# The end of an encoder kernel: the last expert's rows written over the normed output instead of summed into it

### What is the reference?

```python
def reference(...):
    ...
        h = _rmsnorm(x, norm_ffn[l])
        x = x + _expert_choice_moe(h, w_router[l], w_gate[l], w_up[l], w_down[l])
    return _rmsnorm(x, norm_final)

def _expert_choice_moe(h, w_router, w_gate, w_up, w_down):
    ...
    gate, idx = lax.top_k(jnp.swapaxes(affinity, 1, 2), capacity)      # capacity 128
    xg = jax.vmap(lambda hb, ib: hb[ib])(h, idx)
    act = silu(xg @ w_gate) * (xg @ w_up)                              # per expert
    y = (act @ w_down) * gate[..., None]
    return zeros.at[idx].add(y)

def _rmsnorm(x, gain):
    return x * lax.rsqrt(jnp.mean(x * x, axis=-1, keepdims=True) + NORM_EPS) * gain
```

### Which lines change?

The row tiles of `x_mid` are normed and stored without the last expert's rows. Tiles 0 and 1 are loaded, together with the gain row, during the last expert's units (into `store`, free since the choice of tokens, and a new tile), squared, normed between two weight splits, and so done inside the expert. Tiles 2 to 7 are loaded into freed raw buffers as before; ScalarE begins their squares when its last split is over. GpSimd gathers the 128 rows of `x_mid` that the last expert chose into `xg` during the expert; after the last matmul VectorE adds the weighted result to them in one instruction, ScalarE squares that ninth tile, and VectorE norms tiles 4 to 7 and then these rows. Once all eight stores have landed, GpSimd writes the 128 rows over the output with an indirect DMA, and waits for it. The 0/1 matrix and the matmuls with it (`put_row`, `sum_row`) go away. A Sqrt with no use of its result stands after one of ScalarE's last splits.

```diff
...
         weight_now = sb("weight_now", [P, 1])
         token_now = sb("token_now", [P, 1], U32)
         token_next = sb("token_next", [P, 1], U32)
-        own_token = sb("own_token", [P, 1])
-        stat = sb("stat", [P, 5, NT])
+        stat = sb("stat", [P, 5, NT + 1])
+        early_sb = sb("early", [P, D])
+        squares = sb("squares", [P, D])
         idle = sb("idle", [P, 2])
+        act_idle = sb("act_idle", [P, 1])
         pool_idle = sb("pool_idle", [P, 2])
         gate_ps = psum("gate_ps", [P, 2, 512])
         up_ps = psum("up_ps", [P, 2, 512])
...
         turn = [psum(f"turn{b}", [P, 4, P]) for b in range(2)]
         LAST = EXPERTS - 1
-        X_RAW = [(UNITS - RAW + m) % RAW for m in range(NT // 2)]
-        gain_row = raw[(UNITS - RAW + NT // 2) % RAW][:, 0:D]
-        places = raw[(UNITS - RAW + NT // 2) % RAW][:, D:D + P]
-        own_row = part[(UNITS - 4) % PARTS][0][:, 0:SEQ]
...
+        X_RAW = [None] + [(UNITS - RAW + m) % RAW for m in range(NT // 2 - 1)]
+        gain_row = y_sb
+        early = [store, early_sb]
+        EARLY = len(early)
+        OWN = NT
+        END_GROUPS = ((0, 2), (2, 4), (4, OWN + 1))
+        EARLY_IN = {8 + 2 * t: t for t in range(EARLY)}
+        SQUARE_AT = {12: 0, 14: 1}
+        MEAN_AT, SQRT_AT, ROOT_AT = 14, 16, 17
+        NORM_AT = {18: 0, 20: 1}
         def x_tile(t):
-            return raw[X_RAW[t // 2]][:, (t % 2) * D:(t % 2) * D + D]
+            return early[t][:] if t < EARLY else raw[X_RAW[t // 2]][:, (t % 2) * D:(t % 2) * D + D]
...
                     sp.wait_ge(w_split, UNITS * e + k + 1)
                     load(e + (k + RAW) // UNITS, (k + RAW) % UNITS)
+                    if last and k in EARLY_IN:
+                        t = EARLY_IN[k]
+                        if t == 0:
+                            sp.wait_ge(scattered, 16 * LAST)
+                            sp.dma_start(gain_row[:], norm_final.unsqueeze(0).to_broadcast([P, D])).then_inc(gain_in, 16)
+                        sp.dma_start(x_tile(t), x_mid[t * P:(t + 1) * P, :]).then_inc(x_in[t], 16)
+                if last:
+                    for m in range(1, NT // 2):
+                        sp.wait_ge(w_split, UNITS * LAST + UNITS - RAW + m)
+                        sp.dma_start(raw[X_RAW[m]][:].rearrange("p (c n) -> p c n", c=2),
+                                     x_mid[2 * m * P:2 * (m + 1) * P, :].rearrange("(c p) n -> p c n", p=P)
+                                     ).then_inc(x_in[EARLY + m - 1], 16)
             loop(sp, body)
-            sp.wait_ge(scattered, 16 * LAST)
-            for m in range(NT // 2):
-                sp.wait_ge(w_split, UNITS * LAST + UNITS - RAW + m + 1)
-                sp.dma_start(raw[X_RAW[m]][:].rearrange("p (c n) -> p c n", c=2),
...
             for t in range(NT):
                 sp.wait_ge(normed, t + 1)
                 sp.dma_start(out[0, t * P:(t + 1) * P, :], x_tile(t)).then_inc(out_stored, 16)
...
             def body(e, last):
                 if last:
+                    pool.wait_ge(x_turned, 2 * EXPERTS)
+                    pool.indirect_dma_start(xg[:], None, x_mid, bass.IndirectOffsetOnAxis(ap=token_next[:, 0:1], axis=0)
+                                            ).then_inc(gathered, 16)
                     return
                 pool.wait_ge(indices_next, e + 2)
                 pool.wait_ge(x_turned, 2 * e + 2)
...
             loop(pool, body)
+            pool.wait_ge(out_stored, 16 * NT)
+            pool.wait_ge(own_normed, 1)
+            pool.indirect_dma_start(out[0], bass.IndirectOffsetOnAxis(ap=token_next[:, 0:1], axis=0), xg[:], None
+                                    ).then_inc(own_placed, 16)
+            pool.wait_ge(own_placed, 16)
         @block.scalar
         def _(act):
             act.sem_inc(y_taken, 1)
...
                 split_high(0, k)
             for u in range(2):
                 x_part(0, u)
+            def square_rows(t):
+                if t < OWN:
+                    act.wait_ge(x_in[t if t < EARLY else EARLY + t // 2 - 1], 16)
+                else:
+                    act.wait_ge(own_added, 1)
+                if t:
+                    act.wait_ge(squared, t)
+                nc.scalar.activation(squares[:], x_tile(t) if t < OWN else xg[:], ACT.Square, accum_out=stat[:, 0, t:t + 1]
+                                     ).then_inc(squared, 1)
+            def root(g):
+                first, end = END_GROUPS[g]
+                act.wait_ge(meaned, g + 1)
+                nc.scalar.activation(stat[:, 1, first:end], stat[:, 3, first:end], ACT.Sqrt).then_inc(rooted, 1)
             def body(e, last):
                 for p in range(UNITS):
...
                         split_high(e, k)
                     elif not last:
                         split_high(e + 1, k - UNITS)
+                    if last and k in SQUARE_AT:
+                        square_rows(SQUARE_AT[k])
+                    if last and k == SQRT_AT:
+                        root(0)
+                    if last and k == UNITS - 2:
+                        nc.scalar.activation(act_idle[:], cst[:, C_EPS:C_EPS + 1], ACT.Sqrt)
+                if last:
+                    square_rows(2)
+                    square_rows(3)
+                    root(1)
+                    for t in range(4, OWN + 1):
+                        square_rows(t)
+                    root(2)
+                    return
                 act.wait_ge(unit_done, PARTS + UNITS * e + UNITS)
-                if last:
-                    for half in range(2):
-                        nc.scalar.activation(y_part[0][:, half * 512:half * 512 + 512], y_ps[:, half, :], ACT.Copy,
-                                             scale=weight[:, LAST:LAST + 1]).then_inc(y_high, 1)
...
                 act.wait_ge(y_free, e + 1)
                 act.wait_ge(indices_now, e + 1)
...
                                      scale=weight_now[:, 0:1]).then_inc(y_taken, 1)
             loop(act, body)
-            for n, t in enumerate(SQUARE_ORDER):
-                if t in IN_PSUM:
-                    act.wait_ge(row_summed, SUM_ORDER.index(t) + 1)
-                    src = IN_PSUM[t][:]
...
         @block.vector
         def _(dve):
...
                 split_low(0, k)
             for u in range(2):
                 x_part(0, u)
+            def mean_of_rows(g):
+                first, end = END_GROUPS[g]
+                dve.wait_ge(squared, end)
+                nc.vector.tensor_scalar(stat[:, 3, first:end], stat[:, 0, first:end], 1.0 / D, EPS, ALU.mult, ALU.add
+                                        ).then_inc(meaned, 1)
+            def root_of_rows(g):
+                at = slice(*END_GROUPS[g])
+                dve.wait_ge(rooted, g + 1)
+                inverse_root(nc, chain, stat[:, 2, at], stat[:, 1, at], stat[:, 3, at], stat[:, 4, at])
+            def norm_row(t):
+                if t == 0:
+                    dve.wait_ge(gain_in, 16)
+                nc.vector.scalar_tensor_tensor(out=x_tile(t), in0=x_tile(t), scalar=stat[:, 2, t:t + 1], in1=gain_row[:],
+                                               op0=ALU.mult, op1=ALU.mult).then_inc(normed, 1)
             def body(e, last):
                 for p in range(UNITS):
...
                         split_low(e, k)
                     elif not last:
                         split_low(e + 1, k - UNITS)
+                    if last and k == MEAN_AT:
+                        mean_of_rows(0)
+                    if last and k == ROOT_AT:
+                        root_of_rows(0)
+                    if last and k in NORM_AT:
+                        norm_row(NORM_AT[k])
                     if p == 6:
                         if last:
...
             loop(dve, body)
-            dve.wait_ge(unit_done, PARTS + UNITS * LAST + UNITS - 3)
-            dve.wait_ge(gain_in, 32)
-            for t in range(NT):
-                ins = nc.vector.tensor_scalar(own_row[:, t * P:(t + 1) * P], places, float(t * P - 1),
...
+            mean_of_rows(1)
             root_of_rows(1)
+            norm_row(2)
+            norm_row(3)
+            dve.wait_ge(gathered, 16 * EXPERTS + 16)
+            dve.wait_ge(unit_done, PARTS + UNITS * EXPERTS)
+            halves = xg[:].rearrange("p (h n) -> p h n", h=2)
+            nc.vector.scalar_tensor_tensor(out=halves, in0=y_ps[:], scalar=weight[:, LAST:LAST + 1], in1=halves,
+                                           op0=ALU.mult, op1=ALU.add).then_inc(own_added, 1)
+            mean_of_rows(2)
+            root_of_rows(2)
+            for t in range(4, NT):
+                norm_row(t)
+            nc.vector.scalar_tensor_tensor(out=xg[:], in0=xg[:], scalar=stat[:, 2, OWN:OWN + 1], in1=gain_row[:],
+                                           op0=ALU.mult, op1=ALU.mult).then_inc(own_normed, 1)
         @block.tensor
         def _(pe):
...
             loop(pe, body)
-            def put_row(t):
-                pe.wait_ge(x_in[t // 2], 16)
```

(60 more changed lines are left out.)

### Where does the old version spend its time?

The page is one execution under the profiler, slowest core; times in us unless marked ns, Lnnn a source line. Parts: engine busy times, 40 slices in busy tenths (PEclk is TensorE's granted clock), DMA queues, the critical chain, the costliest instruction groups (busy, mean ns, idle before and its releaser), DMA issues.

```text
span 2825.2 us, 36904 instructions
## 1 busy us (share of the span) xinstructions
PE 2732.6 (97%) x13578; PEld 2330.2 (82%) x13578; DVE 1916.7 (68%) x1923; ACT 1612.5 (57%) x1470; POOL 214.7 (8%) x230
## 2 busy tenths in 40 slices
PE   7999999999999999957999999999999999999997
PEld 6888887888878888845888888888888888888886
DVE  6523424454554324357888988898889889888986
ACT  6233333353433323325778777777777777777774
POOL 0011010100102111000000000000000000000000
PEclk8999999999999999978999999999999999999998
DMA  4123251521526442356999999999999999999995
GB/s 120 46 97 75 60 100 34 101 71 56 90 51 136 90 101 94 137 225 249 370 383 379 390 374 384 377 390 374 384 379 383 381 382 376 383 383 382 379 373 214
DMA packets 253604, 688.86 MB, mean 244 GB/s; under 512 B 18352, under 2 KB 75952, under 8 KB 253520
## 3 DMA queue, kind: packets, MB, share of 16 engines
q1 hardware_dynamic: 228816, 624.69, 59.3%
q0 software_dynamic: 24704, 63.00, 10.3%
HBM read 633.63 MB, written 54.00 MB: 243 GB/s over the span
## 4 chain that ended last, share of the span: by engine, by line
PE 53%; DVE 2%; DMA 0%; ACT 0%; issue 0%; DVEq 0%; POOLq 0%; ACTq 0%
PE e_gate_ps L2101 17%; PE e_up_ps L2101 17%; PE e_y_ps L2081 17%; PE e_turn L2057 1%; PE e_turn L2041 1%; DVE e_top_at L1923 0%; DVE e_top L1922 0%; DMA e_xg<-h_mid,e_token_next 0%; DVE e_raw L2016 0%; DVE e_silu L1925 0%; DVE e_act L1925 0%; DVE e_raw L2003 0%; ACT e_y L1897 0%; PE e_y_ps L2114 0%; PE e_gate_ps L2120 0%
## 5 line engine op out<-in xcount | busy, mean ns | idle before, releaser
L1911 DVE TENSOR_TENSOR e_part<-e_raw,e_part 128x2048 fp32r<-128x2048 f32 (+2 forms) x576 | 1196.6, 2110 | 181.2 <-ACT e_part L1839 180.0
L1839 ACT ACTIVATE e_part<-e_raw 128x2048 fp32r<-128x2048 f32 (+2 forms) x576 | 1009.2, 1773 | 313.3 <-PE e_y_ps L2081 171.1
L105 PE MATMUL m_proj<-m_hT,m_w_part 128*128 128x512 f32 (+1 forms) x2352 | 558.1, 395 | 4.9 <-DVE m_hT L864 3.1
L105 PEld LDWEIGHTS m_proj<-m_hT,m_w_part 128*128 128x128 f32 (+1 forms) x2352 | 437.0, 187 | 107.3 <-issue 9.0
L2081 PE MATMUL e_y_ps<-e_part,e_actT 128*128 128x512 f32 x2112 | 497.6, 392 | 0.0
L2101 PE MATMUL e_gate_ps<-e_part,e_xgT 128*128 128x512 f32 (+1 forms) x2304 | 495.8, 373 | 1.5 <-DVE e_xgT L1916 1.5
L2101 PE MATMUL e_up_ps<-e_part,e_xgT 128*128 128x512 f32 (+1 forms) x2304 | 489.0, 371 | 0.0
L2101 PEld LDWEIGHTS e_gate_ps<-e_part,e_xgT 128*128 128x128 f32 x2304 | 422.3, 188 | 62.6 <-issue 1.9
L2101 PEld LDWEIGHTS e_up_ps<-e_part,e_xgT 128*128 128x128 f32 x2304 | 421.6, 188 | 59.9
L2081 PEld LDWEIGHTS e_y_ps<-e_part,e_actT 128*128 128x128 f32 x2112 | 392.7, 188 | 79.3
L844 DVE TENSOR_TENSOR m_w_part<-m_w_raw,m_w_part 128x1024 fp32r<-128x1024 f32 (+1 forms) x93 | 112.2, 1211 | 147.0 <-ACT m_w_part L517 146.9
(11 more groups left out here) (276 smaller groups left out, 1861.0 us busy)
## 6 DMA issues: line engine op xcount, KB each, us to landing
e_raw<-in_w_down_dram SPq DMA_DIRECT2D x160, 1024.0 KB, 7.2
e_raw<-in_w_gate_dram SPq DMA_DIRECT2D x128, 1024.0 KB, 8.1
e_raw<-in_w_up_dram SPq DMA_DIRECT2D x128, 1024.0 KB, 8.8
e_raw<-in_w_gate_dram SPq DMA_DIRECT2D x64, 768.0 KB, 9.0
e_raw<-in_w_up_dram SPq DMA_DIRECT2D x64, 768.0 KB, 6.2
m_w_raw<-in_w_in_dram SPq DMA_DIRECT2D x64, 512.0 KB, 4.5
ret_sum<-m_stage POOLq DMA_DIRECT2D x64, 256.0 KB, 4.8
gla_sum<-m_stage POOLq DMA_DIRECT2D x64, 256.0 KB, 4.7
```

The lines of the kernel that those rows point to most:

```text
L105: last = nc.tensor.matmul(out, x_at(x[xi], kc), w_at(w[wi], kc), start=start and kc == 0 and (xi, wi) == (0, 0), stop=stop and kc == chunk ...
L1839: nc.scalar.activation(part[k % PARTS][0][:, 0:size(k)], raw[k % RAW][:, 0:size(k)], ACT.Copy).then_inc(w_high, 1)
L1911: nc.vector.tensor_tensor(part[k % PARTS][1][:, 0:size(k)], raw[k % RAW][:, 0:size(k)], part[k % PARTS][0][:, 0:size(k)], ALU.subtract).th ...
```

### What were the times without the change?

| | us |
|---|---|
| median of 3 runs (2826.24 to 2826.49) | 2826.47 |
| profiled execution, its own time | 2827.06 |
| profiled execution, its span in the trace | 2825.2 |
| TensorE busy | 2732.6 (97%) |
| VectorE busy | 1916.7 (68%) |
| ScalarE busy | 1612.5 (57%) |
| GpSimd busy | 214.7 (8%) |

### What happened to the run time?

The kernel needs nearly the same time, 0.18% less.

The changed kernel takes 2822.06 us (median of 18 runs, 2818.58 to 2824.89) against 2826.81 us for the kernel before, run beside it (18 runs, 2825.40 to 2830.09): ratio 0.9982, 95% interval 0.9975 to 0.9989. The gain is about 5 us where about 13 were forecast, and the time lies above the stated range.

A forecast was written before the change was run, and what follows sets the result against it. TensorE was taken to bound the kernel up to its last matmul. Replacing the 32.3 us tail by 18.5 us saves 13.8 us, less 1 us allowed stall: likeliest 2813.5 us, range 2810 to 2818.

The forecast's parts named there:

- a new tail of 18.5 us: Behind the last matmul: weighted add, ninth square, four norms, last store and GpSimd's indirect write, 13.8 us less than before.
- the old tail of 32.3 us: Behind the old kernel's last matmul: weighting, 0/1 matmuls, adds, squares, two roots and eight norms, all needing that matmul.
- 1 us of TensorE stall: Inside the last expert: allowed for two squares, a root with table load and two norms, about 7 us on both engines.
- the last store's landing: In the new tail: the last store lands 2.8 us after issue, 11.8 us behind the last matmul.
- Norms of the last tiles: In the new tail: norms start about 4.0 us behind the last matmul; four at 1.2 to 1.28 us, to 9.0 us.
- The indirect write of the 128 rows: At the new tail's end: GpSimd's plain write on quiet engines, estimated at 6.5 us.
- Row tiles 2 and 3 of `x_mid` normed and the squares of tiles 4 to 7 nearly done: Before the last matmul's end: this fits where ScalarE stood idle for 7.05 us and VectorE for most of that.
- VectorE's 10.7 us of waiting in the expert: Inside the last expert: VectorE's splits wait 10.7 us, so it has room for the inserted work, but in clusters.
- The other side: Inside the last expert: inserted work and loads break the splits' lead, TensorE waits some 20 us, 2833 us; slower 0.02.

### Why was the prediction wrong: the tail was right, the allowance inside the expert was not?

The prediction was 2813.5 us (2810 to 2818), and the changed kernel took 2822.06 us. It summed three terms: a new tail of 18.5 us, the old tail of 32.3 us taken away, and 1 us of TensorE stall for the work put inside the last expert. (The tail is all that follows the last matmul of the last expert.)

1. *The tail.* Forecast 18.5 us (the parts as stated, 11.8 us to the last store's landing and 6.5 us for the write behind it, make 18.3); the trace shows 18.6 us. Norms of the last tiles were to start 4.0 us behind the last matmul and started 3.97 us behind the weighted add; the last store was to land 11.8 us behind it and landed at 11.8 us (2813.62 us). The indirect write of the 128 rows, estimated at 6.5 us with its end, took 6.8 us from there to the end of the span, 3.4 us of it from issue to landing. The 6.5 us were not worked out from a row, so their coming so close is in part luck: the row that stood beside them, an adding scatter under full weight traffic, took 12.4 us, and no run shows how much of that is the traffic and how much the add.

2. *What was to be done ahead of the last matmul.* Row tiles 2 and 3 of `x_mid` normed and the squares of tiles 4 to 7 nearly done: both were, and VectorE stood idle for 1.29 us before the last matmul ended.

3. *The stall, where the prediction failed.* The last expert's weights come in 36 units; ScalarE splits a high part off each unit and VectorE a low part, three units ahead of TensorE. The prediction allowed 1 us of stall for about 7 us of work put between these splits, and argued from VectorE's 10.7 us of waiting in the expert. The stretch from the last expert's first matmul to the first instruction that reads its result took 8.7 us longer (101.57 us against 92.87). **The main cause is a wait that the sum had no term for: ScalarE waits for row tile 0 of `x_mid`, whose load took 13.6 us to land, at a place only 7 us behind its issue, and the weight splits behind it in ScalarE's order wait with it.** The load was issued at 2719.81 us, when the split of unit 8 was over; ScalarE came to the square of tile 0, behind its part of unit 12, at about 2726.9 us and stood 6.5 us. With that wait taken away and all the work kept (the squares read another tile), the kernel took 2813.98 us and the stretch was 0.7 us longer than before; with the whole computation kept and the work moved four units later, 2813.92 us and 0.45 us. So the 1 us, which was allowed and not worked out, was about right for the work alone, and the forecast total would have held; what was missed is when the data comes, and that the wait for it stands on ScalarE, not on VectorE.

   The Trainium skill says, in "PSUM — Partial Sum Buffer", section "Engine vs sequencer instructions", that the queues of ScalarE, VectorE and GpSimd are strict FIFO. The trace agrees: the split of the next unit, whose data did not depend on the tile, started only at 2734.45 us, behind the square.

   A row of the kernel before would have warned: its `up` loads of 1 MB, issued from 2690 us on, took a median of 10.7 us to land (count, KB each, median us).

   ```profile
   e_raw<-in_w_up_dram SPq DMA_DIRECT2D x5, 1024.0 KB, 10.7
   ```

   The prediction's sum has landing times for the last store and the indirect write behind it, and none for the early loads.

4. *Why 6.5 us of waiting became 8.7 us.* The wait by itself, with no early work, makes the stretch 3.7 us longer (2818.00 us in all): ScalarE stood 6.9 us there, and the splits' lead of three units took up the rest. The work by itself makes it 0.7 us longer. Together they make it 8.7 us longer, and the traces place the difference. With the wait alone the loss is over with the second tile of `up` (14.52 us instead of 10.88), and VectorE began the SiLU product at 2752.04 us, before TensorE came to it (2753.91 us). With the work as well, the lead is used up when the root and the norms come: VectorE began the product at 2755.45 us, behind the root's arithmetic, a split and a norm, and TensorE stood 2.2 us for it. After that pause TensorE was granted 0.50 of its clock (1.2 GHz) for over 3 us, and 24 matmuls took 7.29 us instead of 5.70 us. That last step is 1.6 us of the 8.7, and with the wait alone the clock stayed at 1.00. The page "TensorE: Matmul & The Clock Gate" of the Trainium skill, section "What's actually happening", has two clocks, 1.2 and 2.4 GHz, and the trace agrees: 0.50 and 1.00.

5. *The other side.* The strongest way to a loss was put as inserted work and extra loads that break the three-unit lead of the splits. The lead did break, but not through the amount of work or the bandwidth that the loads took from the weights: with the loads kept and the early work and its wait left out, the stretch was 92.93 us, as before.

### What carries over to other kernels?

When work is slipped into the stream of an engine that works in its order, price the arrival of its data first, by the landing times of that stretch, and only then its busy time: a small load in a stretch where the DMA engines are full took 13.6 us here, and idle time of the engine doesn't help against a wait that stands ahead of the main work. Put the use as many units behind the load as the landing takes (eight units instead of four were enough); to load earlier instead was not run. Slack is one store for all: a wait and work that cost 3.7 and 0.7 us alone cost 8.7 us together.

### What did the runs show of the hardware?

- A plain indirect write of 128 rows (512 KB) onto quiet DMA engines landed 3.4 us after issue, where the adding scatter into `x_mid` under the weight traffic took 12.4 us. The span of the changed kernel ended 3.1 us after that landing (2813.89 + 3.4 to 2820.4 us), and the trace shows no instruction in that time.
- Row tiles of 512 KB issued among the weight units (768 KB to 1 MB each) at about 400 GB/s landed after 12.9 to 14.1 us (tile 0) and 15.4 to 15.9 us (tile 1) in the changed kernel and all four variants of it: as late as loads of twice the size beside them (the 1 MB `down` units issued from 2715 to 2745 us in the changed kernel: median 13.4 us).
- TensorE's granted clock fell to 0.50 within an expert of the changed kernel after pauses of 2.0, 0.4, 0.9 and 2.2 us with matmuls between them, and was back at 0.98 within 4 us; with the wait alone, after pauses of 1.4, 0.4 and 0.9 us, it stayed at 1.00.
